# Normed rows scaled on ScalarE one group late, and cached keys turned three groups later, in the front of a hybrid encoder layer

## The edit

ScalarE takes over the scaling of normed rows. For q, k and mq groups it does so after the squares of the next group, with one instruction per head (eight for q and k, four for mq). VectorE keeps sums, reciprocal and norm weights; the weights of a key group are applied in the next group's turn, ahead of that group's reciprocal. The pacing formula has new constants, with one for each kind of group. Cached blocks are turned, kept, stored and reloaded three groups later, and their lower parts are formed between the takes of gb groups.

```diff
-PE_START, PE_GROUP, PE_SHORT, CONV_START, TAP, TAKE = 113.0, 5.6, 1.6, 139.0, 1.5, 1.9
+PE_START, PE_GROUP, PE_SHORT, CONV_START, TAP = 113.0, 5.6, 1.6, 139.0, 1.45
+TAKE = {"q": 1.7, "k": 2.4, "mq": 1.7}
+CACHED_AT = 3
...
 # SyncE
-                    i = g.i - first["ga"] - 1
+                    i = g.i - first["ga"] - CACHED_AT - 1
 # TensorE
-                    if 0 <= g.i - first["ga"] < CACHED:
-                        turn_cached(g.i - first["ga"])
+                    if 0 <= g.i - first["ga"] - CACHED_AT < CACHED:
+                        turn_cached(g.i - first["ga"] - CACHED_AT)
 # ScalarE
+                def scale_rows(g):
+                    m, bank, head = g.norm, g.i % NB, NORMS[g.chunk]
+                    act.wait_ge(s_ri, S0 + m + 1)
+                    if m == MEMS:
+                        act.wait_ge(s_decout, S0 + 16 * DECAY_STORES)
+                    if m >= ROW_RING:
+                        o = norm_groups[m - ROW_RING]
+                        act.wait_ge(s_turn, S0 + turn_index[o.i] + 1)
+                        act.wait_ge(s_nout[m % ROW_RING], S0 + 16 * stored(m % ROW_RING, m))
+                    for h in range(BANK // head):
+                        cols = slice(h * head, (h + 1) * head)
+                        ins = act.activation(rows[0:g.rows, m % ROW_RING, cols], pC[0:g.rows, bank, cols], ACT.Copy, scale=sums[0:g.rows, m % 2, h:h + 1])
+                    ins.then_inc(s_scaled, 1)
...
                         act.activation(squares[0:g.rows, :], pC[0:g.rows, bank, :], ACT.Square).then_inc(s_sq, 1)
+                        if m > MEMS:
+                            scale_rows(norm_groups[m - 1])
                         act.wait_ge(s_ss, S0 + m + 1)
 # VectorE
                     dve.wait_ge(s_sq, S0 + m + 1)
+                    if m >= 2:
+                        dve.wait_ge(s_scaled, S0 + m - 1)
...
-                for i in range(PAST // P):
-                    lower_turned(MEMS + i, P)
-                for g in groups[first["gb"]:first["gb"] + len(SPANS)]:
+                for k, g in enumerate(groups[first["gb"]:first["gb"] + len(SPANS)]):
                     take(g)
+                    if k:
+                        lower_turned(MEMS + k - 1, P)
...
                         taps_until(t.taken + 1)
                         if o.chunk in ("q", "k"):
                             lower_turned(turn_index[o.i], o.rows, gain_T["q"][:, 0:1] if o.chunk == "q" else None)
-                        take_rows(g)
+                        if g.norm > MEMS:
+                            take_gains(norm_groups[g.norm - 1])
+                        take_scales(g)
+                take_gains(norm_groups[-1])
                 taps_until(CT * CW)
```

More of the change, by code:

```diff
@@ L664, in take @@
                                        bias=c.eps[0:g.rows, 0:1]).then_inc(s_rs, 1)
+                        if m < MEMS:
+                            scale_rows(g)
                     elif g.kind == "copy":
@@ L722, in _ @@
                         keep_turned(turn_index[o.i], o.rows, gain_of(o))
-                    if 0 <= g.i - first["ga"] - 1 < CACHED:
-                        keep_turned(MEMS + g.i - first["ga"] - 1, P)
+                    if 0 <= g.i - first["ga"] - CACHED_AT - 1 < CACHED:
+                        keep_turned(MEMS + g.i - first["ga"] - CACHED_AT - 1, P)
                     take(g)
@@ L732, in _ @@
                         upper_w(6 + (g.chunk == "k"), [g.at])
+                scale_rows(norm_groups[-1])
                 for g in norm_groups[-TURN_LAG - 1:]:
@@ L763, in take_sums, with take_scales, take_gains @@
                     dve.wait_ge(s_sq, S0 + m + 1)
+                    if m >= 2:
+                        dve.wait_ge(s_scaled, S0 + m - 1)
                     dve.tensor_reduce(sums[0:g.rows, m % 2, 0:H], squares[0:g.rows, :].rearrange("p (h d) -> p h d", d=head), AX, ALU.add).then_inc(s_ss, 1)
[L766 to L770, removed]
+                def take_scales(g):
+                    m, H = g.norm, BANK // NORMS[g.chunk]
                     dve.wait_ge(s_rs, S0 + m + 1)
                     dve.reciprocal(sums[0:g.rows, m % 2, 0:H], sums[0:g.rows, m % 2, 0:H]).then_inc(s_ri, 1)
[L773 to L781, removed]
+                def take_gains(g):
+                    m, head = g.norm, NORMS[g.chunk]
                     if g.chunk in gains:
+                        heads = rows[0:g.rows, m % ROW_RING, :].rearrange("p (h d) -> p h d", d=head)
                         dve.wait_ge(s_scaled, S0 + m + 1)
-                        dve.tensor_tensor(heads(r), heads(r), gains[g.chunk][0:g.rows, :].unsqueeze(1).broadcast_to([g.rows, H, head]), ALU.mult)\
+                        dve.tensor_tensor(heads, heads, gains[g.chunk][0:g.rows, :].unsqueeze(1).broadcast_to([g.rows, BANK // head, head]), ALU.mult)\
                            .then_inc(s_norm, 1)
@@ L789, in take @@
                         take_sums(g)
-                        take_rows(g)
+                        take_scales(g)
+                        take_gains(g)
                     elif g.kind == "f":
@@ L886, in taps_by @@
                     shorts = sum(o.i > first["ga"] and o.kind in ("ga", "gb") and o.at == 2 for o in groups[:g.i + 1])
-                    norms = sum(o.kind == "norm" and o.i > first["ga"] for o in groups[:g.i])
-                    us = PE_START + PE_GROUP * longs + PE_SHORT * shorts - CONV_START - TAKE * norms
+                    takes = sum(TAKE[o.chunk] for o in groups[:g.i] if o.kind == "norm" and o.i > first["ga"])
+                    us = PE_START + PE_GROUP * longs + PE_SHORT * shorts - CONV_START - takes
                     return max(0, int(us / TAP))
@@ L928, in _ @@
                 for g in groups[first["gb"] + len(SPANS):]:
+                    if 2 <= g.i - first["gb"] - 2 < PAST // P:
+                        taps_until(taps_by(g))
+                        lower_turned(MEMS + g.i - first["gb"] - 2, P)
                     if g.kind == "gb":
```

## What the kernel has to compute

```python
def project_in(x, norm_w, w_in, b_f):
    z = rmsnorm(x, norm_w) @ w_in
    q = z[..., OFF_Q:OFF_K].reshape(N, T, H_FOX, HD_FOX)
    k = z[..., OFF_K:OFF_V].reshape(N, T, H_FOX, HD_FOX)
    ...
    a = glu[..., :D_CONV] * jax.nn.sigmoid(glu[..., D_CONV:])
    mq = z[..., OFF_MQ:OFF_G].reshape(N, T, H_MEM, HD_MEM)
...
q = rmsnorm(q, w['fox_qn'])
k = rmsnorm(k, w['fox_kn'])
mq = rmsnorm(mq, w['mem_qn'])
y = lax.conv_general_dilated(full, w_dw[:, None, :], window_strides=(1,), padding='VALID', ...) + b_dw
```

## Baseline

| what | value |
|---|---|
| time, median of 3 runs | 4068.82 us |
| profiled execution's own time | 4066.83 us |
| its span in the trace | 4064.8 us |
| mean granted TensorE clock | 0.929 of full |
| busy: PE, DVE, ACT, POOL | 81%, 67%, 27%, 59% |
| 200 to 400 us: PE busy | 199.2 of 200 us |
| 200 to 400 us: DVE, ACT busy | 184.9, 55.1 us |
| 130 to 160 us: PE busy, PE clock | 19.8 of 30 us, 0.75 |
| last tap ends, first attention product starts | 419.7, 425.0 us |

### Its profile

The page is one execution under the profiler, slowest core; times in us unless marked ns, Lnnn a source line. Parts: engine busy times, 40 slices in busy tenths (PEclk is TensorE's granted clock), DMA queues, the critical chain, the costliest instruction groups (busy, mean ns, idle before and its releaser), DMA issues.

```text
span 4064.8 us, 34737 instructions
## 1 busy us (share of the span) xinstructions
PE 3310.5 (81%) x9642; PEld 1664.3 (41%) x9642; DVE 2737.2 (67%) x6260; ACT 1080.9 (27%) x2505; POOL 2394.7 (59%) x2340
## 2 busy tenths in 40 slices
PE   8899799899999687787777778777877777687786
PEld 7787454544444233333333333333333333333331
DVE  4599662578879676666666666666666666666674
ACT  5222673224422122222222112212121221212221
POOL 6221242365556576766666666666767666666665
PEclk9899899899999799898899999988988988899989
DMA  6325646799999999999999999999999999999998
GB/s 211 98 67 140 170 123 219 265 328 359 346 377 345 389 397 370 380 366 375 370 378 370 370 377 371 367 370 371 370 362 376 376 368 370 376 374 366 371 361 323
DMA packets 438973, 1327.55 MB, mean 327 GB/s; under 512 B 68130, under 2 KB 104134, under 8 KB 438783
## 3 DMA queue, kind: packets, MB, share of 16 engines
q0 software_dynamic: 313344, 1140.99, 73.9%
q1 hardware_dynamic: 116426, 164.54, 12.6%
q10 hardware_dynamic: 9013, 19.81, 1.4%
HBM read 1281.60 MB, written 43.55 MB: 326 GB/s over the span
## 4 chain that ended last, share of the span: by engine, by line
POOL 25%; PE 23%; issue 13%; DMA 12%; another core or an unknown queue 6%; DVE 4%; ACT 1%; ACTq 0%; SPq 0%; POOLq 0%; DVEq 0%
POOL late_u_rows L2327 13%; POOL late_v_rows L2337 12%; PE open_sums_ps L2458 7%; PE open_sums_ps L1760 7%; DMA late_u_rows<-in_peer_u,late_expert_idx 5%; DMA late_v_rows<-in_peer_v,late_expert_idx 4%; PE open_h_T_ps L1774 3%; DVE late_u_rows L2690 2%; PE open_q_and_scores_ps L2381 1%; PE open_sums_ps L1700 1%; DMA open_weight_columns<-in_w_in 1%; DMA open_weight_columns<-in_peer_w_q 0%; DMA mem_T<-in_peer_w_q 0%; PE open_h_T_ps L1818 0%
## 5 line engine op out<-in xcount | busy, mean ns | idle before, releaser
L2458 PE MATMUL open_sums_ps<-late_v_rows,late_diag 128*128 128x512 f32 (+1 forms) x3324 | 1702.5, 647 | 493.2 <-DMA late_v_rows<-in_peer_v,late_expert_idx 269.6
L2690 DVE CUSTOM_DVE_ANT_0 late_u_rows<-late_u_rows,open_rows_ps 128x1024 f32<-128x1024 f32 x944 | 1148.9, 1217 | 742.9 <-DMA late_u_rows<-in_peer_u,late_expert_idx 610.1
L2458 PEld LDWEIGHTS open_sums_ps<-late_v_rows,late_diag 128*128 128x128 f32 (+1 forms) x3324 | 631.8, 202 | 1444.0 <-issue 1372.7
L2337 POOL DMA_INDIRECT late_v_rows<-in_peer_v,late_expert_idx x880 | 842.1, 957 | 538.1 <-issue 227.6
L2327 POOL DMA_INDIRECT late_u_rows<-in_peer_u,late_expert_idx x880 | 867.9, 986 | 280.0 <-issue 251.3
L2504 ACT ACTIVATE late_diag<-identity,late_weights 128x128 f32<-128x128 f32 x770 | 266.8, 391 | 781.8 <-remote 404.3
L2510 ACT ACTIVATE late_gelu<-late_dots 128x4 f32<-128x4 f32 x236 | 48.2, 204 | 1014.8 <-issue 612.6
L1673 POOL DMA_INDIRECT open_u_rows<-in_peer_u,late_expert_idx x115 | 162.4, 1412 | 258.8 <-DVE late_dots L2113 130.2
L487 POOL TENSOR_TENSOR front_w_lower<-front_w_raw,front_w_upper 128x512 fp32r<-128x512 f32 x62 | 94.7, 1547 | 198.3 <-ACT front_w_upper L693 197.1
L1143 POOL TENSOR_SCALAR attn_probs<-attn_probs,attn_row_scale 128x256 f32<-128x256 f32 (+2 forms) x68 | 93.1, 1374 | 191.1 <-DVE attn_row_scale L1254 191.0
L872 DVE SCALAR_TENSOR_TENSOR front_x_and_conv_y<-front_conv_input_T,front_conv_taps,front_x_and_conv_y 128x1118 f32<-128x1118 f32 x120 | 170.7, 1423 | 2.1
(11 more groups left out here) (401 smaller groups left out, 4615.9 us busy)
## 6 DMA issues: line engine op xcount, KB each, us to landing
open_weight_columns<-in_w_in SPq DMA_DIRECT2D x64, 256.0 KB, 4.7
late_u_rows<-in_peer_u,late_expert_idx POOLq DMA_INDIRECT x880
late_v_rows<-in_peer_v,late_expert_idx POOLq DMA_INDIRECT x880
front_w_raw<-in_w_in SPq DMA_DIRECT2D x48, 256.0 KB, 5.4
scr_m<-open_gated SPq DMA_DIRECT2D x42, 256.0 KB
open_weight_columns<-in_peer_w_q SPq DMA_DIRECT2D x32, 256.0 KB, 3.1
open_weight_columns<-in_w_in ACTq DMA_DIRECT2D x32, 256.0 KB, 5.2
w_mem_o<-scr_m SPq DMA_DIRECT2D x14, 512.0 KB, 9.9
```

The source lines that it names most:

```text
L2337: pool.indirect_dma_start(v[m % V_RING][:], None, io["peer_v"][0], bass.IndirectOffsetOnAxis(ap=rows_of(m), axis=0)).then_inc(s_v[m % V_RI ...
L2458: ins = pe.matmul(acc[0:rows, h, :], diag[k % DIAGS][:, 0:rows], v[n % V_RING][:, h * BANK:(h + 1) * BANK], start=(at == (0 if t else AHEA ...
L2690: dve.tensor_tensor_reduce(u[n % U_RING][:], u[n % U_RING][:], h2_rows, 1.0, 0.0, ALU.mult, ALU.add, dots[:, n % COLS:n % COLS + 1]).then_ ...
```

## A guess before measuring

The prediction took TensorE to bound the front up to about 406 us. Its terms, -5 (cached blocks), -5 (fewer taps) and +25 (key groups), gave about +15 us, hence 4084 us, range 4070 to 4095.

## Timing with the edit

Slower: a run takes 0.71% more time than it did.

| | time, us | against before | 95% interval |
|---|---|---|---|
| before | 4067.55 median of 10 (4062.93 to 4086.09) | 1 | |
| changed | 4099.33 median of 10 (4088.54 to 4110.11) | 1.0071 | 1.0055 to 1.0088 |

The change makes the kernel slower: by 29 us by the ratio (22 to 36 by its interval), while the two medians differ by 31.8 us. The profiled execution of the changed kernel took 4099.4 us, with a span of 4097.6 us and a mean granted TensorE clock of 0.924.

The account below looks back on a forecast made before the run.

Parts of the forecast that it names:

- The main cause: Key groups in the front: the store loop spans one group instead of two, 9.2 us against 5.94 between row stores.
- the key groups' loss: Key groups in the front: eight loop steps cost 26 us, about 25 us lost after small offsets.
- TensorE's slack: Key groups in the front: TensorE's own slack hides about 2 us of the 26 us loop cost.
- a late start of the memory queries: End of the key groups: a late start of the memory queries gives back 1 to 2 us.
- Cached blocks turned later: Early front: one wait of about 10 us replaces two and the slow product between them, TensorE about 5 us ahead.
- Fewer taps at the end: End of the front: five convolution taps remain instead of eight and the last scaling leaves VectorE, 5 us less.
- The alternative that was named: Key groups: the loop does not close, only the two gains remain, 4059 us; chance of faster by over 0.2% was 0.12.

## Looking back

### Why the direction was right and the size was not

Forecast was 4084 us with 4070 to 4095 as the range, 15 us slower; measured were 4099 us, by the ratio 29 us slower (22 to 36). Of the 14 us between, the front holds 9.5 in the traces: 8.1 in the key groups, 1.1 because the earlier part saved less than forecast, and 0.3 behind the last group. The other 4.5 us lie outside the front or in the noise.

**The main cause** was named right. After the change a key group's weighted rows are ready one group later. SyncE issues its stores in order, these rows first and the turned block of three groups back behind them; ScalarE can square the next group only when that block's staging buffer is free; and VectorE weights the rows only after that group's sums. The loop that spanned two groups now spans one and sets the pace: key groups follow one another every 9.88 us instead of 5.98. Over eight periods that is 31.2 us. With the two stores issued in the other order, and all else of the change kept, the period was 5.8 us and the kernel ran at 0.9972 of the time before. With nothing but the late norm weights put into the old kernel it ran at 1.0076.

**The term that was too small** is the key groups' loss: forecast 25 us, measured 33.1. Of the 8 us, 5 lie in the loop itself. It was put at 9.2 us with 0.7 us for the norm weights, their time in the old trace. There they started 0.3 us after GpSimd's subtraction for a weight piece had ended, at 331.86 us against 331.54 (timeline of GpSimd, kernel before):

```profile
330.03 1.51 POOL L487 TENSOR_TENSOR front_w_lower<-front_w_raw,front_w_upper 128x512 fp32r<-128x512 f32 x1 [4.42 <-ACT front_w_upper L693]
```

One group later they start 0.1 us after such a subtraction has begun and take 1.70 us in five of the nine groups; in a sixth they start 0.5 us after it and take 1.38. Five times 1.0 us is the 5 us. When GpSimd was made to wait for them, they took 0.68 us and the loop 9.33. The forecast moved an instruction to another moment and kept its old duration without asking what runs beside it there. The Trainium skill's page "SBUF — State Buffer" says in its section "Who interferes with whom" that a VectorE instruction with two inputs in SBUF contends with a GpSimd instruction that reads SBUF, and in its section "SBUF: two separate sides" that the one that starts first holds the shared port pair for its whole instruction while the other blocks fully. The traces agree for this pair: GpSimd's 1.26 us pass first, and the weights, 0.68 us alone, end 0.6 us behind them.

The other 3 us lie at the two ends of the key groups. From the first query squares to the first row store the changed kernel needs 5.8 us more, since the weights come a group later, and from the last row store to the last squares 3.8 us less: together 2.0 us more. The forecast took 1 us off there (26 to 25): 2 us hidden by TensorE's slack, less 1 to 2 for a late start of the memory queries. Its words, that the late start "gives back" 1 to 2, read as a second saving, and then its sum would be 22 to 23, not 25. It had no term for the clock: behind the last wait for weighted rows, of 3.04 us, TensorE ran twelve products at the lower of its two levels, 0.43 us apart instead of 0.23, which by estimate cost 2.4 us. No run was made with that wait alone taken away.

**Cached blocks turned later:** forecast 5 us saved behind one wait of 10 us; measured 3.9 us in the changed kernel, and 4.3 us and a ratio of 0.9982 with this part alone. The size was near, the way was not, so that term was right in part by luck. No wait of 10 us came, only one of 2.4 us: TensorE, freed from its wait for VectorE, ran into the next weights before GpSimd had made them, waited 2.1 us for them in two pieces, and ran the products of that group from 130.8 to 139.2 us at 0.63 us each instead of 0.40. The third cached load, issued at 149.38 us as forecast, met a TensorE that was late already.

**Fewer taps at the end:** forecast 5 us, measured 4.9: five taps in 7.06 us instead of eight in 11.29, and the last scaling gone from VectorE.

**The alternative that was named**, that the loop would not close and the kernel would take 4059 us, did not come about; it is close to what the kernel does with the stores in the other order, about 11 us less than before.

**What stays open:** attention starts 24.5 us later than before by the traces, and the execution is 29 us longer by the ratio. The interval, 22 to 36 us, holds both. In the two profiled executions the part from the first attention product on takes 3639.8 us before and 3648.1 changed; in the other four traces, whose code there is the same, it takes 3640.7 to 3648.6. So one trace of each cannot tell such a difference from chance, and whether the later stages took a part of it is not shown.

### What to carry to other kernels

When a result is made one step later, follow it through every queue that handles it in order, and count how many steps the loop back to its own input now spans: here the loop went from 10 us over two groups, which fits into 11.9, to 9.9 over one, which does not fit into 5.9. An engine relieved of 0.7 us a group is worth nothing if an in-order queue waits for what that engine now does later, and moving one store behind another can be worth more than the relief. For an instruction that moves, take its duration from a moment that has the same neighbours.

### What the runs showed of the hardware

- VectorE's product of a 128x512 tile with norm weights, both in SBUF, took 0.68 us alone and 1.70 us when GpSimd's subtraction of two 128x512 tiles had started 0.1 us ahead of it. In the other order the subtraction gave way: started 0.1 us into a convolution tap of VectorE (1.33 us), it took 2.37 us instead of 1.26 and ended 1.2 us behind the tap.
- The granted clock of TensorE was 0.90 and 0.83 in the two windows where it waited 1.5 to 3.0 us in each group of about 10 us, and 1.00 in the same windows before. It was 1.00 from 381 to 385 us, behind the wait of 1.45 us, and 0.50 from 131 to 139 us, behind a wait of 1.53 us with one of 0.62 in between: the length of the wait just before did not settle it alone.
- Eight ScalarE instructions of 128x64 elements took 1.75 us, 0.22 each, against 0.69 us for VectorE's one over 128x512 elements.
